# Bias tables loaded straight from 16 shifted copies of their vectors, in place of a layout in DRAM

**Profiler page.** The page is one execution under the profiler, slowest core; times in us unless marked ns, Lnnn a source line. Parts: engine busy times, 40 slices in busy tenths (PEclk is TensorE's granted clock), DMA queues, the critical chain, the costliest instruction groups (busy, mean ns, idle before and its releaser), DMA issues.

```text
span 492.4 us, 6228 instructions; the slowest of 8 cores (482.4 to 492.4 us)
## 1 busy us (share of the span) xinstructions
PE 448.4 (91%) x2218; PEld 374.0 (76%) x2218; DVE 338.8 (69%) x630; ACT 270.2 (55%) x407; POOL 100.5 (20%) x50
## 2 busy tenths in 40 slices
PE   8998899999806999999999996989999989999992
PEld 7886688898604787888888875868889988888872
DVE  3584487370104999999999998473786555578893
ACT  4655575370105656666658466445865444477882
POOL 0000000007000255656565553350000000000000
PEclk9999999999956999999999998999999999999998
DMA  6677561558334489999988969635228554989922
GB/s 193 176 220 246 176 192 30 187 122 152 132 124 176 163 266 300 305 320 296 299 244 279 309 201 289 232 108 212 88 73 223 159 155 143 315 250 305 334 97 85
DMA packets 38498, 100.65 MB, mean 204 GB/s; under 512 B 4400, under 2 KB 8512, under 8 KB 38468
## 3 DMA queue, kind: packets, MB, share of 16 engines
q1 hardware_dynamic: 37748, 98.15, 64.2%
q10 hardware_dynamic: 720, 2.11, 1.2%
HBM read 99.16 MB, written 5.29 MB: 212 GB/s over the span
## 4 chain that ended last, share of the span: by engine, by line
PE 51%; DMA 18%; DVE 15%; ACT 7%; issue 6%; POOL 1%; SPq 0%; ACTq 0%; DVEq 0%; POOLq 0%
PE bank L1238 15%; PE bank L1242 15%; PE bank L1240 15%; DMA w_raw<-w_stream 11%; DVE w_lo L938 7%; ACT w_hi L658 3%; DMA xn_raw<-mem_rows 3%; DMA x_raw<-x_turned 3%; PE bank L1346 2%; DVE W L1037 2%; DMA w_raw_own<-w_stream 2%; PE bank L1394 1%; POOL w_lo L608 1%; PE bank L1382 1%; DVE xsq_sum L945 1%
## 5 line engine op out<-in xcount | busy, mean ns | idle before, releaser
L658 ACT ACTIVATE w_hi<-w_raw 128x512 fp32r<-128x512 f32 (+2 forms) x141 | 111.5, 798 | 109.2 <-DMA w_raw<-w_stream 55.4
L938 DVE TENSOR_TENSOR w_lo<-w_raw,w_hi 128x512 fp32r<-128x512 f32 (+2 forms) x119 | 105.6, 898 | 68.8 <-ACT w_hi L658 68.0
L1238 PE MATMUL bank<-w_hi,hn_hi 128*128 128x512 f32 (+2 forms) x304 | 107.8, 389 | 19.0 <-DVE w_lo L938 18.6
L1240 PE MATMUL bank<-w_lo,hn_hi 128*128 128x512 f32 (+2 forms) x304 | 104.2, 377 | 0.0
L1242 PE MATMUL bank<-w_hi,hn_lo 128*128 128x512 f32 (+2 forms) x304 | 104.2, 377 | 0.0
L1238 PEld LDWEIGHTS bank<-w_hi,hn_hi 128*128 128x128 f32 x304 | 57.9, 192 | 31.8 <-DVE w_lo L938 19.4
L608 POOL TENSOR_TENSOR w_lo<-w_raw,w_hi 128x1024 fp32r<-128x1024 f32 (+1 forms) x22 | 52.0, 2361 | 81.1 <-ACT w_hi L658 60.7
L1240 PEld LDWEIGHTS bank<-w_lo,hn_hi 128*128 128x128 f32 x304 | 58.4, 192 | 11.1 <-issue 1.0
L1242 PEld LDWEIGHTS bank<-w_hi,hn_lo 128*128 128x128 f32 x304 | 58.3, 192 | 10.4
L1238 PE MATMUL bank<-hn_hi,w_hi 128*128 128x512 f32 x128 | 40.5, 393 | 4.3 <-DVE w_lo L938 4.3
L1242 PE MATMUL bank<-hn_hi,w_lo 128*128 128x512 f32 x128 | 40.1, 389 | 0.0
(11 more groups left out here) (193 smaller groups left out, 720.1 us busy)
## 6 DMA issues: line engine op xcount, KB each, us to landing
w_raw<-w_stream SPq DMA_DIRECT2D x57, 512.0 KB, 5.4
w_raw<-w_stream SPq DMA_DIRECT2D x81, 256.0 KB, 4.7
x_raw<-x_turned SPq DMA_DIRECT2D x15, 512.0 KB, 5.6
w_raw_own<-w_stream SPq DMA_DIRECT2D x14, 512.0 KB, 5.3
w_raw_out<-w_stream SPq DMA_DIRECT2D x12, 512.0 KB, 5.8
w_raw_early<-w_stream SPq DMA_DIRECT2D x9, 512.0 KB, 4.9
w_raw_idx<-w_stream SPq DMA_DIRECT2D x5, 512.0 KB, 5.7
xn_raw<-mem_rows ACTq DMA_DIRECT2D x4, 512.0 KB, 5.5
```

Source lines behind the costliest of these rows:

```text
L658: act.activation(w_hi[:, n % NW, 0:w], raw, ACT.Copy).then_inc(s.w_high, 1)
L938: dve.tensor_tensor(dst, raw, hi.bitcast(F32), ALU.subtract).then_inc(s.w_low_dve, 1)
L1238: pe.matmul(d, hi, r, start=start, stop=False)
L1240: pe.matmul(d, hi, r, start=False, stop=False)
```

**Timings so far.**

| | before |
|---|---|
| time, median of 3 runs | 493.58 us (492.27 to 494.84) |
| time of the profiled execution | 494.42 us |
| span of its slowest core | 492.4 us |
| busy: TensorE, weight loads | 448.4 us (91%), 374.0 us (76%) |
| busy: VectorE, ScalarE, GpSimd | 338.8 us (69%), 270.2 us (55%), 100.5 us (20%) |
| chain that ended last | PE 51%, DMA 18%, VectorE 15%, ScalarE 7% |
| moved by the DMA engines | 100.65 MB, mean 204 GB/s |

**Computes.**

```python
hn = rms_norm(h, g_norm)
(aq, ak, av, bq, bk, bv, iq, ik, iw, cq, gate) = split(hn @ w_in)
# A: 16 heads, sliding window of whole chunks of 64
logits_a = aq @ ak.T * 64 ** -0.5 + rel_bias[t5_bucket(kpos - qpos)][:16]
# B: 4 heads, the indexer chooses 256 keys for each query
isc = sum_h(iw[h] * relu(iq[h] @ ik.T));  idx = top_k(isc, 256)
logits_b = bq @ gather(bk, idx).T * 128 ** -0.5 + rel_bias[t5_bucket(idx - qpos)][16:20]
# C: 4 heads over 256 memory tokens
mk, mv = split(rms_norm(mem, g_mem) @ w_mem_kv)
y = concat(A, B, C) * silu(gate)
out = rms_norm(h + y @ w_out, g_final)
```

**Patch.** The vectors are stored as 16 copies, each shifted by eight elements. A row for partition 8r + q is then a stretch of copy r, beginning at element 7 - q, so one transfer loads every eighth partition, and eight transfers load a table (or half of it, for `TA`). The two layouts and their DRAM tensors are gone. `TA` comes in two halves instead of four quarters; `TB` by pairs of shifts instead of by heads. Besides, the end of the choice (`chosen`) comes one tick later, behind the low parts of A's queries, and the four loads and squares of memory rows on ScalarE are spread over ticks 2 to 13.

```diff
-CHOSEN_AT, BIAS_AT = T_3B - 1, T_3B + 9
+CHOSEN_AT, BIAS_AT = T_3B, T_3B + 9
-TA_BUILD_AT, TB_BUILD_AT = T_AK + 3, T_AK + 6
-TA_AT = [T_3A + STEP * 14 + 3, T_3B + 4, T_3B + 6, T_3B + 8]
+SHIFTS = 8
+TA_AT = [T_3A + STEP * 14 + 3, T_3B + 4]
 MASK_AT = [T_3B - 3, T_3B + 4, T_3B + 6, T_3B + 10]
 TB_AT = [T_3B + 5, T_3B + 7, T_3B + 9, T_3B + 10]
+PIECE_AT = [2, 5, 8, 11]
...
-        va_dram = nc.dram_tensor("va_dram", (AH, VA_LEN), F32, kind="Internal").ap()
-        vb_dram = nc.dram_tensor("vb_dram", (BH, VB_LEN), F32, kind="Internal").ap()
-        ta_dram = nc.dram_tensor("ta_dram", (AH, P, 256), F32, kind="Internal").ap()
-        tb_dram = nc.dram_tensor("tb_dram", (BH, P, SEQ), F32, kind="Internal").ap()
+        va_dram = nc.dram_tensor("va_dram", (AH, P // SHIFTS, 256 + SHIFTS), F32, kind="Internal").ap()
+        vb_dram = nc.dram_tensor("vb_dram", (BH, P // SHIFTS, SEQ + SHIFTS), F32, kind="Internal").ap()
...
                     sp.wait_ge(s.v_built, 1)
-                    sp.dma_start(va_dram, VA[:, :]).then_inc(s.va_stored, 16)
-                    sp.dma_start(vb_dram, VB[:, :]).then_inc(s.vb_stored, 16)
+                    for V, dram, stored in ((VA, va_dram, s.va_stored), (VB, vb_dram, s.vb_stored)):
+                        first = V[:, P - SHIFTS:P - SHIFTS + dram.shape[2]]
+                        shifted = bass.AP(first.tensor, first.offset, [first.ap[0], [-SHIFTS, P // SHIFTS], first.ap[1]])
+                        sp.dma_start(dram, shifted).then_inc(stored, 16)
...
-                if n == TA_BUILD_AT:
-                    sp.wait_ge(s.va_stored, 16)
-                    sp.dma_start(ta_dram, bass.AP(va_dram.tensor, va_dram.offset + P - 1, [[VA_LEN, AH], [-1, P], [1, 256]]))\
-                      .then_inc(s.ta_built, 16)
-                if n == TB_BUILD_AT:
-                    sp.wait_ge(s.vb_stored, 16)
-                    sp.dma_start(tb_dram, bass.AP(vb_dram.tensor, vb_dram.offset + P - 1, [[VB_LEN, BH], [-1, P], [1, SEQ]]))\
-                      .then_inc(s.tb_built, 16)
...
-                    sp.dma_start(TA[:, 4 * c:4 * c + 4, :], ta_dram[4 * c:4 * c + 4].rearrange("h p k -> p h k"))\
-                      .then_inc(s.ta_loaded[c], 16)
+                    for q in range(SHIFTS):
+                        rows = va_dram[8 * c:8 * c + 8, :, SHIFTS - 1 - q:SHIFTS - 1 - q + 256].rearrange("h r k -> r h k")
+                        sp.dma_start(TA[q::SHIFTS, 8 * c:8 * c + 8, :], rows).then_inc(s.ta_loaded[c], 16)
...
-                    sp.dma_start(TB[:, h, :], tb_dram[h]).then_inc(s.tb_loaded, 16)
+                    for q in range(2 * i, 2 * i + 2):
+                        rows = vb_dram[:, :, SHIFTS - 1 - q:SHIFTS - 1 - q + SEQ].rearrange("h r k -> r h k")
+                        sp.dma_start(TB[q::SHIFTS, :, :], rows).then_inc(s.tb_loaded, 16)
...
-                if 2 <= n < 3 + NPIECE:
-                    if n > 2:
-                        square(n - 3)
-                    if n < 2 + NPIECE:
-                        piece(n - 2)
+                for i in range(NPIECE):
+                    if n == PIECE_AT[i]:
+                        piece(i)
+                    if n == PIECE_AT[i] + 2:
+                        square(i)
...
-                if n == CHOSEN_AT:
-                    chosen()
                 for half, tick in enumerate((T_3B - STEP + 1, T_MK - 1)):
...
+                if n == CHOSEN_AT:
+                    chosen()
                 if n == CQ_AT:
```

More of the change, by code:

```diff
@@ L190 @@
 PRE_AT = [T_3B + 11, T_3B + 12, T_MK + 5, T_MK + 26, T_MK + 28, T_MK + 30, T_MK + 31]
+PIECE_AT = [2, 5, 8, 11]
+assert len(PIECE_AT) == NPIECE and PIECE_AT[-1] + 2 < T_IQ
 RES_AT = [T_MK + 8, T_MK + 11, T_MK + 14, T_MK + 17]
@@ L226, in __init__ @@
         self.vb_stored = sem("vb_stored")
-        self.ta_built = sem("ta_built")
-        self.tb_built = sem("tb_built")
         self.ident_zero = sem("ident_zero")
@@ L283, in __init__ @@
         self.cqT_ready = sem("cqT_ready")
-        self.ta_loaded = [sem(f"ta_loaded{i}") for i in range(4)]
+        self.ta_loaded = [sem(f"ta_loaded{i}") for i in range(2)]
         self.ta_masked = sem("ta_masked")
@@ L546, in _ @@
                         sp.wait_ge(s.w_used, T_3A + STEP * KT // 2)
-                        sp.wait_ge(s.ta_built, 16)
-                        sp.wait_ge(s.tb_built, 16)
+                        sp.wait_ge(s.va_stored, 16)
                     c = TA_AT.index(n)
-                    sp.dma_start(TA[:, 4 * c:4 * c + 4, :], ta_dram[4 * c:4 * c + 4].rearrange("h p k -> p h k"))\
-                      .then_inc(s.ta_loaded[c], 16)
+                    for q in range(SHIFTS):
+                        rows = va_dram[8 * c:8 * c + 8, :, SHIFTS - 1 - q:SHIFTS - 1 - q + 256].rearrange("h r k -> r h k")
+                        sp.dma_start(TA[q::SHIFTS, 8 * c:8 * c + 8, :], rows).then_inc(s.ta_loaded[c], 16)
                 if n in TB_AT:
-                    h = TB_AT.index(n)
-                    if h == 0:
+                    i = TB_AT.index(n)
+                    if i == 0:
+                        sp.wait_ge(s.vb_stored, 16)
                         sp.wait_ge(s.w_low, POOL_LOWS[EXTRA_AT[1][0].stop])
                         sp.wait_ge(s.w_low_dve, DVE_LOWS[EXTRA_AT[1][0].stop])
-                    sp.dma_start(TB[:, h, :], tb_dram[h]).then_inc(s.tb_loaded, 16)
+                    for q in range(2 * i, 2 * i + 2):
+                        rows = vb_dram[:, :, SHIFTS - 1 - q:SHIFTS - 1 - q + SEQ].rearrange("h r k -> r h k")
+                        sp.dma_start(TB[q::SHIFTS, :, :], rows).then_inc(s.tb_loaded, 16)
                 if n == T_3B + 14:
@@ L633, in _ @@
                     pool.wait_ge(s.sel_done, 2)
-                    pool.wait_ge(s.tb_loaded, 64)
+                    pool.wait_ge(s.tb_loaded, 16 * SHIFTS)
                     pool.tensor_tensor(TB[:, h, :], TB[:, h, :], W[:, :], ALU.add).then_inc(s.tbm_ready, 1)
@@ L797, in _ @@
                     i = MASK_AT.index(n)
-                    act.wait_ge(s.ta_loaded[i], 16)
+                    act.wait_ge(s.ta_loaded[i // 2], 16 * SHIFTS)
                     act.wait_ge(s.const_loaded, 64)
```

**Outcome.** Faster: a run takes 4.0% less time than it did.

| | before | after |
|---|---|---|
| time, median | 493.22 us (492.27 to 494.84, 4 runs) | 474.09 us (473.29 to 476.08, 4 runs) |
| ratio to the kernel before | | 0.9595, 95% interval 0.9562 to 0.9627 |
| profiled execution, span of its slowest core | 494.42, 492.4 us | 474.64, 471.9 us |
| busy TensorE | 448.4 us (91%) | 447.7 us (95%) |
| moved by the DMA engines | 100.65 MB | 96.95 MB |

The kernel is 19.1 us faster. From here on, times are medians of undisturbed runs: in some executions the cores of one die are granted a lower clock for part of the time, and those are left out of every comparison.

What follows compares the result with a forecast made beforehand. The prediction took TensorE to bound the kernel almost everywhere, except where the weights stop. 493.6 - 20.7 (stall and restart) + 2 (no VectorE pause) - 1 (other terms, net) = about 474 us, range 468 to 481 us.

Steps and rivals of the forecast that it cites:

- The size of the stall: Where the weights stop, from 116 us: 18.0 us of TensorE standing still plus 2.7 us of low clock, 20.7 us gone.
- The 2 us given back: Scores, masking and choice now follow each other with no pause for VectorE: 2 us set against the gain.
- How the layouts hold up the weights: Ahead of a 34.7 us weight tile on its queue: few engines with long lists, not bandwidth; second layout on a quarter.
- The other terms, net 1 us: Last projection stage: 2.9 us less waiting, against more table bytes and 16 more transfers issued; 1 us net gain.
- The end of the choice: Start of last projection stage: TensorE no longer waits behind it for the queries' low part, 2.9 us less.
- The squares: Memory squares spread out under a TensorE that is fully busy: worth nothing.
- The table loads: Before last projection stage, weights already late: half a megabyte more of first bias table, 16 more transfers; gain becomes 1 net.
- The strongest counter-case: Row reads at 4-byte shifts are slow, so loads hold up weights by 20 us later: 497 us; chance of slower 0.02.

**Why the prediction was right, and where it was not.**

**The time.** 474 us was predicted, in a range of 468 to 481 us, and 474.09 us was measured. The main cause is the one that was named: the two DRAM-to-DRAM layouts stood ahead of the weights on the same queue, and TensorE ran dry. With both layouts put back into the new kernel, read by nothing, it took 493.9 us, 0.9993 of the time of the kernel before (0.9941 to 1.0044): they are worth 19.8 us. TensorE had stood still for 18.0 us around 140 us before the change and for 0.8 us after it. That the total came out within 0.1 us is luck in part, as the smaller terms below were off and cancelled.

**The size of the stall: nearly right.** The sum took 18.0 us of standing still and 2.7 us of restart at a granted clock of 0.56, 20.7 us in all, and gave 2 us back for a VectorE without a pause. The layouts cost 19.8 us. The 2 us given back were not seen: in the stage of scores and masking TensorE stands still for 0.8 us after the change (140 to 150 us), and for 0.8 us before it too (170 to 180 us).

**How the layouts hold up the weights: right in kind, and more than was said.** The prediction read a DMA share of 0.21 as a few engines with long lists, not a lack of bandwidth, and pointed to the second layout with its four outer rows. With that layout alone put back into the new kernel the DMA share stood at 0.26 over 7 us and at 0.25 over 5 us, at 102 to 105 GB/s, as four fully busy engines of the 16 give it. With it spread over 16 outer rows in the old kernel, same bytes, the time fell to 0.9828 of before (0.9698 to 0.9957, two runs), about 8 us, and TensorE's standing still from 18.0 to 9.9 us. So few engines are part of the loss, a little under half by the trace, and not nearly all of it.

What the prediction did not have is TensorE's lead on the weights: a delay inside it costs nothing. Put back by itself the second layout cost 6.7 us (480.8 us), and the first by itself nothing measurable (474.3 us); together 19.8 us. The first, with its 2048 rows of 1 KB, kept 0.84 to 0.88 of the engines busy at only 180 to 195 GB/s, and TensorE lost 0.8 us there, no more than without it: as far as the traces show, the delay stayed inside the lead. With the second alone the weight tile behind it landed at 134.4 us and TensorE stood still for 3.6 us; with both it landed 12.3 us later and TensorE stood still for 13.5 us more. Nor do only the transfers wait: in the old kernel the issue of one weight tile behind the second layout held the queue's issuer for 20.4 us, where 0.33 us is the median.

The Trainium skill, "DMA: Bandwidth & Descriptors", section "Why a DMA increments its semaphore by 16 and not by 1", states that the slowest dimension on both sides of a transfer sets on how many of the 16 engines it runs, so four outer rows mean four engines. The share of 0.25 to 0.26 agrees with it. The Trainium skill, "DMA: Bandwidth & Descriptors", section "Queues, rings and completion order", states that each engine takes up its ring's work in order; the wait of 34.7 us of a weight tile issued behind the layouts agrees with it.

**The other terms, net 1 us.** The end of the choice, one tick later, was to give 2.9 us, the later table loads to take 2 back, the squares to be nothing. The net came out near: the new kernel with both layouts still in it took the time of the old one, 0.9993 (0.9941 to 1.0044). But it is the sum of larger parts. With the end of the choice back in its old place the kernel took 478.0 us (476.8 to 480.1, three runs), about 4 more; TensorE's wait at the start of the last projection stage, 4.6 us before the change, is 1.1 us after it and 2.9 us with the choice back. So 1.8 us of the 4 are seen at that wait. Over the whole stage from 250 to 340 us TensorE stood still for 6.4 us before the change and for 6.7 us after it: what the choice gave is lost again there, most of it (2.5 us) behind the table loads.

**The squares: wrong.** Spreading the loads and squares of memory rows was called worth nothing, because TensorE is fully busy beside them. That is so on one of the two slowest cores (core 6) and not on the other (core 2), from which the page before was taken: there TensorE was busy for 36.8 of the 40 us from 20 to 60 us, and `DMA xn_raw<-mem_rows` holds 3% of the page's chain. Five of the eight cores lost 1.0 to 3.2 us before the change, none after it. With the loads and squares back in their old ticks the kernel took 476.2 us (475.8 to 476.8, four runs), about 2 more, and on its slowest core TensorE lost 3.0 us between 40 and 60 us: ScalarE waited up to 4.2 us for memory rows with the weights' high part behind it.

**The table loads: right sign, too small.** The prediction set about 2 us for half a megabyte more of bytes where weights are late and for 16 more transfers issued. After the change eight transfers in a row keep the queue's issuer for 5.0 us (0.58 us each, against 0.33 us for a weight tile); the DMA engines are 0.98 busy meanwhile, at 243 GB/s. The next tile is late, and TensorE loses 2.5 us with the clock at 0.83 in that window (2.3 to 3.9 us over the eight cores); in the old kernel it was busy throughout there. The remainder, 19.8 + 4 + 2 us from the runs less the 19.1 us won, would put the whole at 6 to 7 us, as an estimate whose parts are each uncertain by 1 us or more; only the 2.5 us and the slower clock are seen directly. Whether the issues or the bytes weigh more stays open: no kernel was run with these issues spread over several ticks.

**The strongest counter-case** was that shifted 4-byte reads from a small region are slow in themselves and would return at the table loads, for 497 us. They did not: the 16 loads of A's table landed in a median of 4.5 us and the 8 of B's in 8.3 us, and the time did not come back.

**What to carry to other kernels.**

A large transfer on the queue that also carries the weights is judged by the lead that TensorE has at that moment: here one was free and two in a row cost nearly three times the sum of both, so test them together. Look at the DMA share in windows of a few microseconds: here it stood at 0.25 while a transfer with four outer rows ran. Give such a transfer 16 outer rows, but count its issues, and think twice before putting eight of them in front of a weight tile; a DRAM-to-DRAM layout that a shifted store can replace is better left out. Ask for small side inputs several ticks before the engine that splits the weights has to wait for them, and read more than one core before calling an engine fully busy.

**What was not expected of the hardware.**

Costs of transfers on one queue did not add: 0.3 and 6.7 us alone, 19.8 us together. The issue of a quarter-megabyte weight tile, 0.33 us in the median, took 20.4 us behind the layout on four rows, and at most 3.2 us where that layout had 16. A transfer with eight-fold strided partitions takes the issuer 0.54 to 0.75 us, against 0.38 to 0.44 us for the eight table loads before, and a quarter-megabyte load to 16 partitions lands in 8.3 us, where half a megabyte to 128 partitions took 5.3 us.
